# A decoder step's MLP: another order of the down products, and LayerNorm begun among the last two

## The diff under test

The down products 2 and 7 swap places, in both chunks and both layers. Product 7's operands are then all formed one product sooner, so gain and bias are loaded at step 102 in place of 106. Tiles 0 to 3 are complete after product 7 (now `LAST - 2`), and their LayerNorm moves to the front of the output order, ahead of the samples: ScalarE takes the moments of tiles 0, 1 and 2 inside the loop (steps 105, 106, 108), VectorE finishes tiles 0 and 1 inside the loop (steps 107 and 108). The steps that belong to product 2's sample rows move by four. Behind the loop `finish(6)` now stands before `add_tile(2)`, `finish(7)` before `add_tile(3)`; since the samples stand fifth in `ORDER`, indices 5 to 8 are tiles 4 to 7, as before.

```diff
-ORDER = (NT,) + tuple(range(NT))
+ORDER = (0, 1, 2, 3, NT, 4, 5, 6, 7)
...
-DN_ORDER = (3, 4, 1, 5, 2, 7, 6)
+DN_ORDER = (3, 4, 1, 5, 7, 2, 6)
...
-                if s == UNITS - 6:
-                    sp.wait_ge(*summed.done(("r", FIRST_ENTRY[LAST] - 1)))
+                if s == UNITS - 10:
+                    sp.wait_ge(*summed.done(("r", FIRST_ENTRY[LAST - 1] - 1)))
                     sp.dma_start(gb, cfg["g"].to_broadcast([P, D])).then_inc(gb_loaded, 16)
                     sp.dma_start(bb, cfg["b"].to_broadcast([P, D])).then_inc(gb_loaded, 16)
...
-                if s == 48:
+                if s == 52:
                     act.wait_ge(s_rest, 3)
                     act.wait_ge(xs_loaded, 16)
-                    act.wait_ge(worked, 48)
+                    act.wait_ge(worked, 52)
                     sops_rounded(4, 0, 16)
...
                 elif m < 4:
-                    act.wait_ge(*added.done((("d", LAST - 1, m // 2), (1, 1))))
+                    act.wait_ge(*added.done((("d", LAST - 2, m // 2), (1, 1))))
...
-            act.wait_ge(cleared, 2)
-            for i, m in enumerate(ORDER):
-                moments(i, t[i % 2], rows_of(m), acc[m][0:rows_of(m), :])
+                if s == 0:
+                    act.wait_ge(cleared, 2)
+                if s in (UNITS - 7, UNITS - 6, UNITS - 4):
+                    moments({UNITS - 7: 0, UNITS - 6: 1, UNITS - 4: 2}[s])
+            for i in range(3, NTT):
+                moments(i)
...
-                if r in (44, 48):
-                    i = r == 48
+                if r in (44, 52):
+                    i = r == 52
...
-                if s == 47:
+                if s == 51:
                     dve.wait_ge(xs_loaded, 16)
                     sample_differences()
-                if s == 49:
+                if s == 53:
                     sops_rest(4, 0, 16)
...
             def fold_sample():
                 dve.wait_ge(s_added, 4)
-                dve.wait_ge(*summed.done(("r", FIRST_ENTRY[LAST] - 1)))
...
+                if s == UNITS - 5:
+                    dve.wait_ge(gb_loaded, 32)
+                    finish(0)
+                if s == UNITS - 4:
+                    finish(1)
             fold_sample()
-            dve.wait_ge(gb_loaded, 32)
-            for i in range(4):
-                finish(i)
+            finish(2)
+            finish(3)
             add_tile(0)
             add_tile(1)
             finish(4)
             finish(5)
+            finish(6)
             add_tile(2)
-            finish(6)
+            finish(7)
             add_tile(3)
-            finish(7)
             finish(8)
```

More of the change, by code:

```diff
@@ L3221, in sample_steps, with moments @@
                     sops_rounded(3 * c + 3, 8, 16)
-                if s == 48:
+                if s == 52:
                     act.wait_ge(s_rest, 3)
                     act.wait_ge(xs_loaded, 16)
-                    act.wait_ge(worked, 48)
+                    act.wait_ge(worked, 52)
                     sops_rounded(4, 0, 16)
-            def moments(i, u, rows, y):
-                m = ORDER[i]
+            def moments(i):
+                m, u = ORDER[i], t[i % 2]
+                rows, y = rows_of(m), acc[m][0:rows_of(m), :]
                 if rows == NS:
```

## What the kernel has to compute

```python
def layer_norm(x, g, b):
    xf = x.astype(jnp.float32)
    mu = jnp.mean(xf, axis=-1, keepdims=True)
    var = jnp.mean(jnp.square(xf - mu), axis=-1, keepdims=True)
    y = (xf - mu) * lax.rsqrt(var + LN_EPS) * g.astype(jnp.float32) + b.astype(jnp.float32)
    return y.astype(x.dtype)

def sq_relu_mlp(x, w_up, w_down):
    return jnp.square(jax.nn.relu(x @ w_up)) @ w_down
...
# every layer: x <- layer_norm(ALPHA * x + sq_relu_mlp(x, w_up, w_down), g, b)
# D_MODEL = 1024, D_FF = 4096, all in float32
```

## The kernel as it stood

| | before |
|---|---|
| time, median of 3 runs | 2931.08 us |
| time of the profiled execution | 2933.86 us |
| its span | 2932.1 us |
| TensorE busy (PE) | 2734.4 us, 93% |
| VectorE busy (DVE) | 1958.9 us, 67% |
| ScalarE busy (ACT) | 1212.5 us, 41% |
| granted TensorE clock, mean | 0.966 |

### One profiled run, no edit

The page is one execution under the profiler, slowest core; times in us unless marked ns, Lnnn a source line. Parts: engine busy times, 40 slices in busy tenths (PEclk is TensorE's granted clock), DMA queues, the critical chain, the costliest instruction groups (busy, mean ns, idle before and its releaser), DMA issues. The chain is left out here.

```text
span 2932.1 us, 40404 instructions
## 1 busy us (share of the span) xinstructions
PE 2734.4 (93%) x15671; PEld 2283.9 (78%) x15671; DVE 1958.9 (67%) x3297; ACT 1212.5 (41%) x2073; POOL 41.8 (1%) x52
## 2 busy tenths in 40 slices
PE   8998899999996979999999995999889999999996
PEld 7997788887884757888888884788777888888884
DVE  5556445445335766788859888676756778858788
ACT  4323234234223335453355435454535453354534
POOL 0000000000000110000000000000000000000000
PEclk9998899999997989999999997999999999999998
DMA  4004412435888964553557434121324553557433
GB/s 160 32 25 116 155 60 100 184 139 188 307 270 299 368 242 184 194 215 119 186 183 263 167 125 168 61 98 47 118 72 180 194 204 117 188 184 258 172 115 133
DMA packets 153420, 483.13 MB, mean 165 GB/s; under 512 B 21336, under 2 KB 36888, under 8 KB 149592
## 3 DMA queue, kind: packets, MB, share of 16 engines
q1 hardware_dynamic: 153240, 480.67, 46.9%
HBM read 434.19 MB, written 102.25 MB: 183 GB/s over the span
## 5 line engine op out<-in xcount | busy, mean ns | idle before, releaser
L3123 ACT CAST f_W_hi<-f_W_raw 128x1024 fp32r<-128x1024 f32 x224 | 235.2, 1052 | 470.9 <-DVE f_W_raw L3309 447.1
L3019 PE MATMUL f_ps<-f_R_hi,f_W_hi 128*128 128x512 f32 x896 | 353.5, 395 | 9.2 <-DVE f_R_lo L3343 9.2
L3019 PE MATMUL f_ps<-f_R_lo,f_W_hi 128*128 128x512 f32 x896 | 352.4, 393 | 0.0
L3019 PE MATMUL f_ps<-f_R_hi,f_W_lo 128*128 128x512 f32 x896 | 352.1, 393 | 0.0
L3048 PE MATMUL f_ps<-f_W_hi,f_R_hi 128*128 128x512 f32 x896 | 350.7, 391 | 1.1 <-DVE f_R_lo L3343 1.1
L3048 PE MATMUL f_ps<-f_W_lo,f_R_hi 128*128 128x512 f32 x896 | 350.6, 391 | 0.0
L3048 PE MATMUL f_ps<-f_W_hi,f_R_lo 128*128 128x512 f32 x896 | 349.5, 390 | 0.0
L3298 DVE TENSOR_TENSOR f_W_lo<-f_W_raw,f_W_hi 128x1024 fp32r<-128x1024 f32 x224 | 273.1, 1221 | 33.7 <-ACT f_W_hi L3123 33.7
L3355 DVE TENSOR_TENSOR f_h<-f_h,f_ps 128x1024 f32<-128x1024 f32 x128 | 153.3, 1218 | 155.7 <-PE f_ps L3001 107.3
L3019 PEld LDWEIGHTS f_ps<-f_R_hi,f_W_hi 128*128 128x128 f32 x896 | 169.5, 189 | 44.0 <-issue 9.6
L3048 PEld LDWEIGHTS f_ps<-f_W_hi,f_R_hi 128*128 128x128 f32 x896 | 168.1, 188 | 41.9 <-issue 1.9
(11 more groups left out here) (512 smaller groups left out, 5671.5 us busy)
## 6 DMA issues: line engine op xcount, KB each, us to landing
f_W_raw<-in_w_up SPq DMA_DIRECT2D x112, 512.0 KB, 3.6
f_W_raw<-in_w_down SPq DMA_DIRECT2D x112, 512.0 KB, 3.5
f_b<-in_w_up SPq DMA_DIRECT2D x80, 512.0 KB, 4.7
f_b<-in_w_down SPq DMA_DIRECT2D x80, 512.0 KB, 4.5
f_R_raw<-xT_f SPq DMA_DIRECT2D x40, 512.0 KB, 5.8
w_group<-in_w_in_ab SPq DMA_DIRECT2D x9, 2048.0 KB, 10.9
f_b<-xT_f SPq DMA_DIRECT2D x32, 512.0 KB, 6.0
out<-in_cache_dil_kv SPq DMA_DIRECT2D x8, 2016.0 KB
```

The source lines that it names most:

```text
L3019: last = pe.matmul(out[:, f * 512:(f + 1) * 512], wp[:, ws], xp[:, xs], start=(k == 0 and i == 0), stop=(k == 3 and i == 2))
L3123: nc.scalar.copy(w_hi[u % W_SLOTS][:, :], w_raw[u % W_SLOTS][:, :]).then_inc(w_high, 1)
```

## Timing with the edit

New time over old: 1.0019, so close to no change.

The changed kernel takes 2936.71 us (median of 18 runs, 2933.56 to 2943.0) against 2931.22 us for the kernel before (18 runs, 2928.59 to 2934.99). The ratio is 1.0019, 95% interval 1.0012 to 1.0026: it is 5.5 us slower, between 3.5 and 7.6 us.

A forecast was written before the change was run, and what follows sets the result against it. VectorE's queue was taken to bound each MLP's end: 2878.9 + 46.8 + 5.8 = 2931.5 us against 2928.6 us, 2.9 us later per layer, about 5.8 us in all, giving 2936.8 us, range 2929.5 to 2939.5.

The forecast's parts named there:

- one wait of VectorE (4.2 us): Near each MLP's end, VectorE waits 4.23 us for the sample tile's moments on ScalarE; forecast to disappear.
- two new ones (5.8 us): Behind the loop, VectorE waits for ScalarE's moments of tiles 6 and 7, about 2.9 us each, 5.8 us per MLP.
- a little more work: Behind product 2's first adds: two more adds (2.3 us) and the later sample add (0.6 us), on top of 43.9 us.
- TensorE's later end: In each MLP's last product, TensorE ends later, but VectorE's own queue was forecast to hide it.
- the line of 0.2%: Bound between outcomes: faster by over 0.2% chance 0.08, within 0.2% 0.47, slower by over 0.2% 0.45.
- VectorE alone sets the end behind the next-to-last product: Near each MLP's end, TensorE paces VectorE only up to the next-to-last product's adds; then VectorE alone sets the end.
- 46.8 us of work: VectorE's work behind product 2's first adds: the same 43.9 us, two more adds 2.3 us, later sample add 0.6 us.
- beginning the LayerNorm early fills no idle time: Starting LayerNorm earlier moves it before the last product's preparation, filling no VectorE idle time after the next-to-last product's adds.
- the strongest rival afterwards: Rival in the experiments: TensorE's 6.0 us stall in layer 1's last product sets the end; no chance given.
- the new product order would not show in the first chunk: First chunk: no step has slack so small that the reordering should show there.
- The length of the product that was put ahead: Next-to-last product ends one product without samples later, about 4 x 5.6 = 22.4 us, so its first adds start at 2878.9 us.

## Afterwards

### Why the prediction was right

The forecast was that each MLP trades one wait of VectorE (4.2 us) for two new ones (5.8 us) and gets a little more work, while TensorE's later end stays hidden: 2.9 us more for each MLP, 2936.8 us in all. The kernel took 2936.71 us, 5.5 us more than the 2931.22 us before (ratio 1.0019, interval 1.0012 to 1.0026). The forecast had named the line of 0.2% as the place where it lies, and the interval leaves both sides of that line open.

**The main cause.** The change saves one wait of VectorE and adds two others in each MLP, and VectorE alone sets the end of each MLP. The added waits come from the order behind the loop: the adds of tiles 6 and 7 now stand directly before the finish of the same tile, so VectorE stands idle while ScalarE takes that tile's moments and root, 2.81 us each time in the trace. With only that order put back, the changed kernel took 2925.24 us, ratio 0.9974 to the kernel before (interval 0.9962 to 0.9985), and both waits were gone from the trace. With only that order taken over by the kernel before, it took 2945.83 us, ratio 1.0051 (1.0037 to 1.0065), and both waits were there. So without this one step the change was a gain of about 0.26% (interval 0.15 to 0.38%).

**The sum by its terms.** In layer 1, from VectorE's first adds of the fourth down product (the second chunk's product 5, called the common point here) to its last operation, each row a kernel that was traced:

| step | VectorE, us | difference |
|---|---|---|
| kernel before | 97.9 | |
| product order alone | 99.2 | +1.3 |
| and moments early, samples fifth, new order behind the loop | 100.7 | +1.5 |
| and two finishes inside the loop (the whole change) | 100.2 | -0.45 |
| the whole change, order behind the loop put back | 94.4 | -5.8 |

The second step is the lost wait of 4.2 us against two new ones: -4.2 + 5.8 = +1.6 us, measured +1.5 us. Each exposed wait costs 2.9 us: the first operation of the tile's finish starts 3.50 us after its add (2915.31 to 2918.81 us), and 0.60 us after it (2914.88 to 2915.48 us) where the order behind the loop was put back. That is 2.81 us of idle time, and 0.1 us by which the two operations otherwise overlap.

**That VectorE alone sets the end behind the next-to-last product** was right, and a little more holds: in the kernel before VectorE last waited for TensorE at 2859.22 us, by 0.38 us, so its queue set the end from one product earlier on. The sum was not touched by this, since it started from where the adds of product 7 stood in the trace. The trace of the whole change shows no idle time of VectorE from the first adds of product 2, now the next-to-last (2876.80 us), to its end (2929.09 us) but the two waits: 52.3 us, where the forecast put 46.8 us of work and 5.8 us of waits, 52.6 us.

**That beginning the LayerNorm early fills no idle time** was right almost to the end. Moving the finishes of tiles 0 and 1 out of the loop again made VectorE end only 0.45 us later. The gain of the early start is the other half: when the moments of the first tile are taken inside the loop, the 4.2 us for which VectorE had waited for the first moments behind the loop are gone. Part of that wait had been a table load of ScalarE, 1.28 us before the first root; in the changed kernel the load stands inside the loop (ScalarE's timeline):

```profile
2866.28 0.19 ACT L3244 ACTIVATION_READ_ACCUMULATOR f_h<-w_group,f_mean 128x1 f32 x1
2866.49 1.28 ACT L3247 ACT_TABLE_LOAD   x1
2867.78 0.29 ACT L3247 ACTIVATE f_r<-f_var,f_eps 128x1 f32<-128x1 f32 x1
```

There it delays one cast and makes VectorE wait 1.06 us, in a stretch that TensorE paces anyway: the first adds of product 2 start 47.95 us after the common point, just as with the product order alone, where the load still stands behind the loop. The Trainium skill, page "ScalarE: Activation LUTs", section "What ACT_TABLE_LOAD costs", gives about 1283 ns for the load and about 1380 ns for a drain with it. The trace agrees with the first figure (1.28 us) and shows no room for the second: the operation before the load ends at 2866.47 us and the root starts at 2867.78 us.

**That TensorE's later end would be hidden** was right, and it was the strongest rival afterwards. TensorE waited 6.0 us in the last product, had a mean granted clock of 0.82 there against 1.00 before, and ended 10.2 us later than before, counted from the common point. With the two early finishes behind the loop its wait fell to 1.6 us, and the kernel was not faster (2938.9 us, ratio 1.0032, interval 1.0023 to 1.0042). With the order behind the loop put back its wait was 7.6 us, and the kernel was the fastest of all: the trace shows no idle time of VectorE behind product 2's first adds, and it took up the last tile 4.0 us after TensorE's end. The Trainium skill, page "Perfetto Trace Analysis", section "Optimization Strategies", advises, where the matmul engine waits for other engines, to optimize those of them that block the critical path, so that the matmul engine keeps going. In this stretch keeping it going was not the measure: taking 4.4 us of its wait away won nothing, and taking VectorE's two waits away won 5.8 us for each MLP.

**That the new product order would not show in the first chunk** held in the traces. From the MLP's first matmul to the common point the kernel before took 609.8 us in layer 0 and 618.1 us in layer 1; with only the order behind the loop taken over it took 611.1 and 619.5 us. The four kernels with the new product order took 609.5 to 611.0 us and 618.1 to 619.5 us. The longer times stand where the lower clock level at the MLP's start lasted longer, with either product order.

**What was off.** Two terms were somewhat large. The length of the product that was put ahead was taken as 22.4 us, and the first adds of product 2 moved by 22.1 us in layer 1 and 21.8 us in layer 0; and the stretch behind them took 52.3 us in both layers in place of 52.6 us. So the loss was 2.3 us in layer 1 and 1.9 us in layer 0, in place of 2.9 us. Together that is 4.3 us by the trace, and the timed 5.5 us (3.5 to 7.6 us) agrees with it. That the median fell within 0.1 us of the forecast is luck: the terms bear out 4.3 of the 5.8 us. Whether the remaining 1.2 us of the timed difference is anything but the scatter of single runs (2933.56 to 2943.0 us for the changed kernel) stays open.

### What to carry to other kernels

Where two engines hand one tile to and fro in a static order, put another tile's work between the operation that completes a tile and the first operation that needs the other engine's answer about it; here each such gap left empty cost 2.9 us on the engine that sets the end. Work that is moved earlier inside the queue of the engine that sets the end gains only the idle time it fills or removes (here 0.45 us for two finishes, and 4.2 us for the first moments), so count that engine's idle times behind the last point at which another engine paces it, before and after. A stall on the busiest engine of the whole program (TensorE, 93%) need not cost time; here 6.0 to 7.6 us of it cost none. Look whether the next engine's queue still has work when the stalled result arrives.

### What the runs showed of the hardware

In the kernel with the order behind the loop put back, the chain of waits leads through TensorE's last matmuls to the add at 2910.94 us, though VectorE was not idle there: its operation before starts at 2909.74 us and takes 1.28 us. The add takes tile 6, and in the program the last matmuls of tile 6 stand ahead of the 24 of tile 7, as the timeline of TensorE has them:

```profile
2904.94 0.40 PE L3048 MATMUL f_ps<-f_W_hi,f_R_lo 128*128 128x512 f32 x1
2905.17 0.39 PE L3048 MATMUL f_ps<-f_W_hi,f_R_hi 128*128 128x512 f32 x1
```

So tile 6 was complete at about 2905.3 us, and TensorE's end at 2910.9 us only coincides with the add. A step of that chain is worth checking against the idle time of the row itself.

Behind a wait of 4.60 us, first matmuls of an MLP ran at the lower of the two clock levels (granted clock 0.50, 0.63 us each) and went over to 0.39 us each. In layer 1 the rows of 0.63 us reach from 2213.44 to 2216.4 us before the change, behind three faster ones, and from 2209.98 to 2215.1 us after it, in code that is the same in both. From the MLP's first matmul to the common point the two traces differ by 1.2 us in layer 0 and 1.4 us in layer 1. That is scatter between executions, which the change does not cause, and together it is a good part of what the change does cause.
